# GpSimd's norm powers one row later, and ten, four, none and none of V's sixteen rows on VectorE in the routing's four steps

## The chip, the cores and the metric

One core of one Trainium2 chip runs the whole program. The metric is the device time of one execution in microseconds, the median of several runs.

## The reference, cut to what matters

One layer of a streaming encoder works on 1024 prompt tokens and 128 sample tokens of width 1024: projections and two kinds of attention, then a sum over chosen experts, then a gate. The part that fills most of the time is the sum over experts:

```
def _peer(c, w_query, sub_keys, expert_u, expert_v):
    q = (c @ w_query).reshape(t, 8, 2, 128)
    s = einsum('thpd,pnd->thpn', q, sub_keys)
    s1, i1 = top_k(s[:, :, 0], 16); s2, i2 = top_k(s[:, :, 1], 16)
    cand = all 16*16 sums of s1 and s2
    top, sel = top_k(cand, 16)
    idx = i1 * 128 + i2 of the chosen
    g = softmax(top)
    act = gelu(einsum('td,thkd->thk', c, expert_u[idx]))
    return einsum('thk,thkd->td', g * act, expert_v[idx])
```

Each token takes 8 heads x 16 experts, so 128 rows of U and 128 rows of V, each of 1024 floats, out of tables of 16384 rows. `c` is the RMS-normed row that comes out of the attention (normed by heads first), a product with `w_out`, an addition to the input and a second norm.

## The kernel before, in words

The tokens stand in nine tiles of 128, one token on each partition. A tile has 128 **rows**: row r is one expert for each of the tile's tokens. GpSimd gathers the row of U with an indirect DMA (`gather_u`, L648) into one of four buffers, and the row of V (`gather_v`, L665), sixteen rows behind, into one of eight. VectorE multiplies the row of U with `c` and sums it (`dot`, L1579). Sixteen rows are a **step** (a head); after a step ScalarE takes the gelu and VectorE the coefficients (L1608). A row of V is then added in one of two ways, which the table `vector_rows(step)` sets: TensorE multiplies it with a diagonal matrix of the coefficients that ScalarE made (L1228, L845, two halves of 512 columns), or VectorE adds coefficient times row to an accumulator (`add_row`, L1593) just behind the next row's dot.

While a tile e gives its rows, the same engines prepare tile e+1: in its rows 0 to 63 the attention, in rows 64 to 127 the **routing**, which is steps 4 to 7 of the tile. Every engine's order is written by hand: `go(end)` writes the work of the rows up to `end`, and between two calls of it stands a piece of the routing. `route_at(e, k)` is row 64 + k of tiles 1 to 6 (in tiles 0 and 7 the 64 values of k are pressed into rows 80 to 127). Below, "row k" is counted so, from the start of the routing. In the kernel before, the routing's first twenty rows stand like this:

- k=2: VectorE squares the heads (`square_heads`, L1626 to L1628); GpSimd takes the power -0.5 (`power(t, 0)`, L637, 128x8).
- k=4: VectorE norms the heads (`norm_heads`, L1634, L1636); TensorE turns them (`turn_heads`, L783), ScalarE copies them out of PSUM (L1190).
- k=5 and k=7: TensorE makes the two halves of the product with `w_out` (`project_heads`, L788).
- k=10: VectorE adds them to the input and squares (`square_tokens`, L1643, L1646, L1648); GpSimd takes the second power (`power(t, 1)`, L637, 128x1).
- k=12: VectorE norms (`norm_tokens`, L1653), which gives the next tile's `c`.
- k=13 to k=18: TensorE turns it (`turn_tokens`, L783), makes the queries (`queries`, L788), turns and matches them (L815, L824), ScalarE copying in between.
- k=20: VectorE looks for the best scores (`best_sides`, L1658 and on), waiting for ScalarE's copy of them (L1206); rows 33 to 58 hold the rest of the choice.

GpSimd runs four rows ahead of VectorE, as far as the four buffers of U let it: `gather_u(r)` waits until the dot of row r-4 is done. A power is put behind the gathers of `U_RING` (4) more rows than the k of the squares that it needs. So `power(t, 1)` stands behind the gathers of row k=13. Engines take their instructions strictly in order, so a wait at the head of one holds everything behind it.

After the rows of the last tile begin (tile 8), the finish of each finished tile f goes on beside them, with two more norms (`norm_sum`, `norm_out`, L2071 and L2089) whose powers GpSimd takes in `root` (L699).

Of the kernel before, what the change touches and what calls it, by code (L numbers as in the profile page):

```python
# [15 lines left out]
TP = 8  # L16
# [23 lines left out]
HEADS, TOP, SIDE = 8, 16, 128  # L40
ROWS = HEADS * TOP
STEPS = HEADS * T
U_RING, V_RING, DIAGS = 4, 8, 4
# [15 lines left out]
def vector_rows(step):  # L59

    e, s = divmod(step, HEADS)
    if 0 < step < 5:
        return tuple(range(15))
    if step < 8:
        return ((1, 3, 5, 7, 9, 11, 13), (5, 11), ())[step - 5] if step else ()
    if step == STEPS:
        return (1, 3, 5, 7, 9, 11, 13)
    if e == TP:
        return (1, 3, 5, 8, 11, 13) if s == 0 else (7, 8, 10, 11, 13, 14) if s == 1 else (1, 3, 5, 7, 9, 11, 13)
    if e == TP - 1 and 0 < s < 6:  # L70
        return (7, 9, 10, 11, 13, 14) if s == 1 else (1, 2, 4, 5, 7, 8, 10, 11, 13, 14)
    if e == TP - 1 and s >= 6:
        return (6, 13)
    if s == 0:
        return (2, 5, 8, 11, 14)
    if s == 1:
        return (7, 9, 11, 12, 14) if e > 4 else (7, 9, 11, 14)
    if s < 4:
        return (2, 5, 8, 11, 14) if e > 4 else (2, 6, 10, 14)
    return ((2, 6, 10, 14), (2, 6, 10, 13), (6, 13), ())[s - 4]  # L80


def attend_and_sum_experts(nc, const, ins, qk_turned, new_rows, heads, summed, y):
# [12 lines left out]
    with ExitStack() as ctx:  # L96
# [311 lines left out]
        def choices_made(t):  # L408

            return t + QUARTERS  # L410
# [220 lines left out]
        @block.gpsimd  # L631
        def _(pool):
            def power(t, n):

                width = (8, 1)[n]
                pool.wait_ge(mean_done, 2 * t + (n + 1))
                nc.gpsimd.tensor_tensor(stat[:, 2, 0:width], stat[:, 1, 0:width],  # L637
                                        const.minus_half.broadcast_to((P, width)), ALU.pow).then_inc(rstd_done, 1)

            def gather_u(r):  # L640
                e, at = divmod(r, ROWS)
                if e == 0 and at % (ROWS // QUARTERS) == 0:
                    pool.wait_ge(idx_done, at // (ROWS // QUARTERS) + 1)
                elif at == 0:
                    pool.wait_ge(idx_done, choices_made(e))
                if r >= U_RING:
                    pool.wait_ge(u_used, r - U_RING + 1)
                pool.indirect_dma_start(u_rows[r % U_RING][:, :], None, ins["expert_u"],  # L648
                                        bass.IndirectOffsetOnAxis(ap=idx_tile[:, e % 2, at:at + 1], axis=0)
                                        ).then_inc(u_in[r % U_RING], 16)  # L650

            def gather_v(g):
                e, at = divmod(g, ROWS)
                old = g - V_RING
                if g == 0:
                    for k in (KD, VD, KS, VS):
                        pool.wait_ge(rows_out[k], 16 * EARLY)
                    for n in range(4):
                        pool.wait_ge(turned_out[n], 16 * EARLY)
                    pool.wait_ge(p_mean_done, EARLY + 1)  # L660
                if old >= 0 and on_vector[old]:
                    pool.wait_ge(v_added, by_vector[old + 1])
                elif old >= 0:
                    pool.wait_ge(v_used, by_tensor[old + 1])
                pool.indirect_dma_start(v_rows[g % V_RING][:, :], None, ins["expert_v"],  # L665
                                        bass.IndirectOffsetOnAxis(ap=idx_tile[:, e % 2, at:at + 1], axis=0)
                                        ).then_inc(v_in[g % V_RING], 16)

            def power_input(t):
                pool.wait_ge(p_mean_done, t + 1)  # L670
                nc.gpsimd.tensor_tensor(p_stat[:, 2:3], p_stat[:, 1:2], const.minus_half, ALU.pow).then_inc(p_rstd_done, 1)

            row = [-ROWS]

            def go(end):
                for r in range(row[0], end):
                    if r >= 0:
                        gather_u(r)
                    if r >= TOP:
                        gather_v(r - TOP)  # L680
                    for t in range(2, T):
                        if halves_by(r - U_RING) // 2 <= USES * (t - 1) + 4 < halves_by(r - U_RING + 1) // 2:
                            power_input(t)
                row[0] = max(row[0], end)

            nc.gpsimd.memset(qd[:, :, :], 0.0).then_inc(cleared, 1)
            nc.gpsimd.memset(qs[:, :, :], 0.0).then_inc(cleared, 1)
            pool.wait_ge(filled, 1)
            power_input(0)
            power_input(1)  # L690
            for e in range(-1, TP):
                go(route_at(e, 2) + U_RING)
                power(e + 1, 0)
                go(route_at(e, 10) + U_RING)
                power(e + 1, 1)

            def root(n, count):
                pool.wait_ge(f_mean_done, count)
                nc.gpsimd.tensor_tensor(fstat[:, n, 2:3], fstat[:, n, 1:2], const.minus_half, ALU.pow  # L699
                                        ).then_inc(f_rstd_done, 1)  # L700

            for f in range(TP):
                go(ROWS * TP + TOP * f + 7)
                root(0, squares_in(f))
                go(ROWS * TP + TOP * f + 10)
                if f:
                    root(1, squares_out(f - 1))
                go(ROWS * TP + TOP * f + TOP)
            for g in range(ROWS * T - TOP, ROWS * T - 4):
                gather_v(g)  # L710
            root(1, squares_out(TP - 1))
            for g in range(ROWS * T - 4, ROWS * T):
                gather_v(g)
            root(0, squares_in(TP))
            root(1, squares_out(TP))

        @block.tensor
        def _(pe):
# [354 lines left out]
            for e in range(TP):  # L1073
                pe.wait_ge(scores_done, 4 * e + 4)
                if e < TP - 1:
                    for m in range(4):
                        attending_step(e, m)
                else:
                    attend_samples()
                t = e + 1  # L1080
                go(route_at(e, 4))
                turn_heads(t)
                go(route_at(e, 5))
                project_heads(t, 0)
                go(route_at(e, 7))
                project_heads(t, 1)
                go(route_at(e, 13))
                turn_tokens(t)
                go(route_at(e, 14))
                queries(t, 0)  # L1090
                go(route_at(e, 16))
                queries(t, 1)
                go(route_at(e, 17))
                turn_queries(t, 0)
                go(route_at(e, 18))
                match(t, 0)
                queries(t, 2)
                go(route_at(e, 21))
                turn_queries(t, 1)
                go(route_at(e, 22))  # L1100
                match(t, 1)
                queries(t, 3)
                go(route_at(e, 25))
                turn_queries(t, 2)
                go(route_at(e, 26))
                match(t, 2)
                go(route_at(e, 27))
                turn_queries(t, 3)
                go(route_at(e, 28))
                match(t, 3)  # L1110
                go(route_at(e, 32))
                go(route_at(e, 48))
                go(route_at(e, 64))
# [447 lines left out]
        def _(dve):  # L1561
# [416 lines left out]
            for e in range(-1, TP):  # L1978
# [6 lines left out]
                go(route_at(e, 1))  # L1985
                go(route_at(e, 2))
                square_heads(t)
                go(route_at(e, 4))
                norm_heads(t)
                go(route_at(e, 10))  # L1990
                square_tokens(t)
                go(route_at(e, 12))
                norm_tokens(t)
                if e < 0:
                    for g in range(QUARTERS):
# [96 lines left out]
            for f in range(TP):  # L2092
                go(ROWS * TP + TOP * f + 1)
                go(ROWS * TP + TOP * f + 2)
                if f:
                    add_gated(f - 1)
                go(ROWS * TP + TOP * f + 3)
                square_sum(f)
                go(ROWS * TP + TOP * f + 4)
                if f:  # L2100
                    square_out(f - 1)
                go(ROWS * TP + TOP * f + 6)
                norm_sum(f)
                go(ROWS * TP + TOP * f + 8)
                if f:
                    norm_out(f - 1)
                go(ROWS * TP + TOP * f + TOP)
# [114 lines left out]
```

## Time and profile before

| what | value |
|---|---|
| median of 3 runs | 4135.24 us (4115.4 to 4136.44) |
| the profiled execution's own time | 4120.1 us |
| its span, first to last instruction | 4118.3 us |
| mean granted TensorE clock | 0.922 |
| busy: PE, DVE, ACT, POOL | 80%, 71%, 29%, 67% |
| queue of the gathers (q0) | 1208.11 MB, 78.2% of the 16 engines' span |

PE is TensorE, DVE is VectorE, ACT is ScalarE, POOL is GpSimd. In a timeline a line has the start in us from the span's start, the duration in us, the engine, the line of the program, the operation, what it writes and reads, how many instructions were merged, and in brackets how long the engine stood idle before it and what ended that. One row of V on TensorE shows as four matmul records (x4). The granted clock is given as a share of 2.4 GHz.

### The profile page before, as it was taken

Reading aid. Unit: us, or ns where it says so; the run is one execution under the profiler, and the core shown is the slowest. Engines: PE = TensorE matmul, PEld = TensorE weight load, DVE = VectorE, ACT = ScalarE, POOL = GpSimd, SP = SyncE. Lnnn points to the kernel's source line nnn. Section 1 sums busy time; section 2 is a strip of 40 time slices with the busy share of each in tenths; the row PEclk is TensorE's granted clock in tenths of the full one; section 3 lists DMA queues with packets and bytes.
Section 4 is the critical chain, followed back from the end, with each engine's and each line's share of the span. In section 5 each row is a group of like instructions: output and inputs, shape, how many; then the busy total and the mean of one; then the engine's idle time right before and its main releaser. Section 6 shows DMA issues by size and latency. Waiting matters only on the chain.

```text
span 4118.3 us, 32609 instructions
## 1 busy us (share of the span) xinstructions
PE 3305.2 (80%) x9404; PEld 1584.9 (38%) x9404; DVE 2909.3 (71%) x5623; ACT 1179.8 (29%) x2269; POOL 2743.2 (67%) x2355
## 2 busy tenths in 40 slices
PE   7869996777978787888788778877888887868877
PEld 3434443333424333443344334433443342323333
DVE  2276764877687678768776877697768676687775
ACT  2312331143124213421353135213531342111121
POOL 0014544777777777777777777777777766567774
PEclk9989998988989999999999999999999998889999
DMA  5347779899999999999999999999999999899996
GB/s 199 103 138 268 264 266 368 312 384 383 340 362 377 354 347 362 364 345 366 355 371 338 360 361 354 335 357 364 353 357 358 357 376 386 315 331 379 380 373 235
DMA packets 452608, 1369.16 MB, mean 332 GB/s; under 512 B 47696, under 2 KB 118224, under 8 KB 451408
## 3 DMA queue, kind: packets, MB, share of 16 engines
q0 software_dynamic: 331776, 1208.11, 78.2%
q1 hardware_dynamic: 95312, 135.89, 9.3%
q10 hardware_dynamic: 25344, 23.07, 1.6%
q8 instruction: 79, 1.29, 0.1%
q14 instruction: 97, 0.79, 0.1%
HBM read 1338.57 MB, written 28.31 MB: 332 GB/s over the span
## 4 chain that ended last, share of the span: by engine, by line
PE 34%; POOL 28%; DMA 12%; DVE 11%; issue 11%; ACT 4%; ACTq 0%; SPq 0%; POOLq 0%; DVEq 0%
POOL u_ring L648 14%; POOL v_ring L665 14%; PE sum_ps L845 12%; PE z_ps L740 6%; PE z_ps L788 6%; DMA u_ring<-expert_u_in,idx_tile 6%; DMA v_ring<-expert_v_in,idx_tile 5%; DVE u_ring L1579 3%; PE sum_ps L740 2%; PE z_ps L878 2%; DVE neg_max L1775 1%; DVE arena L1673 1%; PE out_ps L905 1%; DMA arena<-g_ffn_in 1%; PE z_ps L1044 1%
## 5 line engine op out<-in xcount | busy, mean ns | idle before, releaser
L845 PE MATMUL sum_ps<-v_ring,diag 128*128 128x512 f32 x3196 | 1707.1, 670 | 569.6 <-DMA v_ring<-expert_v_in,idx_tile 422.1
L648 POOL DMA_INDIRECT u_ring<-expert_u_in,idx_tile x1152 | 1362.7, 1183 | 693.5 <-DVE dots L1579 338.5
L1579 DVE CUSTOM_DVE_ANT_0 u_ring<-u_ring,c_rows 128x1024 f32<-128x1024 f32 x1152 | 1406.1, 1226 | 589.8 <-DMA u_ring<-expert_u_in,idx_tile 577.6
L665 POOL DMA_INDIRECT v_ring<-expert_v_in,idx_tile x1152 | 1333.1, 1157 | 351.5 <-issue 324.5
L845 PEld LDWEIGHTS sum_ps<-v_ring,diag 128*128 128x128 f32 x3196 | 621.3, 210 | 1393.6 <-DMA v_ring<-expert_v_in,idx_tile 699.1
L1228 ACT ACTIVATE diag<-ident,coef 128x128 f32<-128x128 f32 x799 | 291.3, 396 | 648.6 <-PE sum_ps L845 578.8
L1593 DVE SCALAR_TENSOR_TENSOR acc<-v_ring,coef,acc 128x1024 f32<-128x1024 f32 x344 | 443.1, 1288 | 8.8 <-DMA v_ring<-expert_v_in,idx_tile 8.5
L788 PE MATMUL z_ps<-weights,arena 128*128 128x512 f32 x768 | 342.4, 599 | 3.3 <-ACT arena L1190 3.3
L740 PE MATMUL z_ps<-weights,arena 128*128 128x512 f32 x576 | 261.4, 605 | 7.3 <-DVE c_rows L1881 3.7
L788 PEld LDWEIGHTS z_ps<-weights,arena 128*128 128x128 f32 x768 | 146.5, 193 | 182.3 <-issue 175.7
L1319 ACT ACTIVATE arena<-z_ps,neg_max 128x128 f32<-128x128 f32 (+7 forms) x128 | 94.8, 741 | 373.0 <-DVE neg_max L1775 372.9
L1775 DVE TENSOR_REDUCE neg_max<-z_ps 128x1 f32<-128x128 f32 (+7 forms) x128 | 96.6, 755 | 140.1 <-PE z_ps L880 139.9
L893 PE MATMUL group_ps<-ident,arena 128*128 128x128 f32 x576 | 103.8, 291 | 104.6 <-ACT arena L1336 88.0
L905 PEld LDWEIGHTS out_ps<-arena 128*128 128x128 f32 x1088 | 148.6, 204 | 75.3 <-issue 62.3
L740 PE MATMUL sum_ps<-weights,v_ring 128*128 128x512 f32 x288 | 142.2, 649 | 20.7 <-ACT v_ring L1257 15.6
L740 PEld LDWEIGHTS z_ps<-weights,arena 128*128 128x128 f32 x576 | 107.9, 193 | 131.6 <-issue 120.1
L905 PE MATMUL out_ps<-arena 128*128 128x64 f32 x1088 | 144.1, 282 | 12.2 <-ACT arena L1336 12.0
L878 PE MATMUL z_ps<-arena,qd 128*128 128x512 f32 (+3 forms) x384 | 149.0, 497 | 1.9 <-ACT arena L1319 1.2
L1216 ACT ACTIVATE gelus<-dots 128x16 f32<-128x16 f32 x72 | 15.5, 216 | 441.3 <-DVE dots L1579 440.7
L1673 DVE FIND_INDEX8 arena<-arena 128x8 uint32<-128x128 f32 (+1 forms) x432 | 134.5, 329 | 0.0
L893 PEld LDWEIGHTS group_ps<-ident,arena 128*128 128x128 f32 x576 | 71.0, 151 | 154.7 <-ACT arena L1336 103.2
L1152 PE MATMUL z_ps<-weights 128*128 128x512 f32 x288 | 128.3, 600 | 0.7 <-ACT weights L1536 0.7
(192 smaller groups left out, 3024.2 us busy)
## 6 DMA issues: line engine op xcount, KB each, us to landing
u_ring<-expert_u_in,idx_tile POOLq DMA_INDIRECT x1152, 6.4
v_ring<-expert_v_in,idx_tile POOLq DMA_INDIRECT x1152, 6.4
weights<-w_in_in SPq DMA_DIRECT2D x6, 2048.0 KB, 16.7
u_ring<-w_query_in SPq DMA_DIRECT2D x16, 512.0 KB, 4.7
weights<-w_out_in SPq DMA_DIRECT2D x2, 4096.0 KB, 24.0
weights<-w_query_in SPq DMA_DIRECT2D x1, 8192.0 KB, 52.5
qk_turned<-arena ACTq DMA_DIRECT2D x24, 256.0 KB, 6.6
arena<-x_all_in SPq DMA_DIRECT2D x9, 512.0 KB, 6.9
```

The source lines that it names most:

```text
L648: pool.indirect_dma_start(u_rows[r % U_RING][:, :], None, ins["expert_u"], bass.IndirectOffsetOnAxis(ap=idx_tile[:, e % 2, at:at + 1], axis=0)
L665: pool.indirect_dma_start(v_rows[g % V_RING][:, :], None, ins["expert_v"], bass.IndirectOffsetOnAxis(ap=idx_tile[:, e % 2, at:at + 1], axis=0)
L740: mm = nc.tensor.matmul(bank, home.aT[:, k, :], w_in[:, k, g * W:(g + 1) * W], start=(k == 0), stop=(k == KC - 1))
L788: mm = nc.tensor.matmul(acc_ps[:, bank, :], inT[:, k, :], weights[:, k, half * W:(half + 1) * W], start=(k == 0), stop=(k == KC - 1))
L845: mm = nc.tensor.matmul(sum_ps[:, half * W:(half + 1) * W], diag[:, by_tensor[g] % DIAGS, :], v_rows[g % V_RING][:, half * W:(half + 1) * ...
L878: nc.tensor.matmul(z[:, a:a + w], q, kt.rearrange("p j k -> p (j k)")[:, a:a + w], start=True, stop=a + w < width)
L893: mm = nc.tensor.transpose(group_ps[:, (k - a) * P:(k - a + 1) * P], src[:, k * P:(k + 1) * P], const.ident)
L905: mm = nc.tensor.matmul(out_ps[:, 64 * h:64 * h + 64], weights_turned(i)[:, k * P:(k + 1) * P], v[:, k, 64 * (h % 2):64 * (h % 2) + 64], s ...
L1228: nc.scalar.mul(diag[:, j % DIAGS, :], const.ident, coef[:, (step - 1) % 2, g % TOP:g % TOP + 1]).then_inc(diag_done, 1)
L1579: nc.vector.tensor_tensor_reduce(row, row, c_rows[e % 2][:, :], 1.0, 0.0, ALU.mult, ALU.add, dots[:, s % 2, r % TOP:r % TOP + 1]).then_inc ...
L1593: nc.vector.scalar_tensor_tensor(acc[:, :], row, weight, acc[:, :], ALU.mult, ALU.add).then_inc(v_added, 1)
L1673: last = nc.vector.max_index(found[:, m, 8 * half:8 * half + 8], vals[:, m, 8 * half:8 * half + 8], src[:, m, :])
```

## The change

The last line of `vector_rows`, which holds for the four steps of the routing in tiles 1 to 6, gives VectorE other rows of V: ten in the first of them in place of four, four (other ones) in the second in place of four, none in the third in place of two, none in the fourth as before. In every tile the powers go one row later on GpSimd, `norm_heads` on VectorE goes from k=4 to k=5, TensorE's `turn_heads` from 4 to 5 and the first half of the product from 5 to 6, and `norm_tokens` from 12 to 13. In the finish, `root(0)`, `norm_sum` and `norm_out` go one row later.

```
-    return ((2, 6, 10, 14), (2, 6, 10, 13), (6, 13), ())[s - 4]
+    return ((1, 2, 4, 5, 7, 8, 10, 11, 13, 14), (1, 3, 5, 7), (), ())[s - 4]
...
             for e in range(-1, TP):
-                go(route_at(e, 2) + U_RING)
+                go(route_at(e, 2) + U_RING + 1)
                 power(e + 1, 0)
-                go(route_at(e, 10) + U_RING)
+                go(route_at(e, 10) + U_RING + 1)
                 power(e + 1, 1)
...
-                go(ROWS * TP + TOP * f + 7)
+                go(ROWS * TP + TOP * f + 8)
                 root(0, squares_in(f))
...
-                go(route_at(e, 4))
+                go(route_at(e, 5))
                 turn_heads(t)
-                go(route_at(e, 5))
+                go(route_at(e, 6))
                 project_heads(t, 0)
                 go(route_at(e, 7))
                 project_heads(t, 1)
...
                 square_heads(t)
-                go(route_at(e, 4))
+                go(route_at(e, 5))
                 norm_heads(t)
                 go(route_at(e, 10))
                 square_tokens(t)
-                go(route_at(e, 12))
+                go(route_at(e, 13))
                 norm_tokens(t)
...
-                go(ROWS * TP + TOP * f + 6)
+                go(ROWS * TP + TOP * f + 7)
                 norm_sum(f)
-                go(ROWS * TP + TOP * f + 8)
+                go(ROWS * TP + TOP * f + 9)
                 if f:
                     norm_out(f - 1)
```

TensorE in the routing's first step, from the turned heads (L783 of `mix`) to the turned tokens (L783 of `c_rows`); L788 are the halves of the product, and each "L845 x2" is one row of V:

```order
 L783 MATMUL z_ps<-ident,mix 128x128 x8
-L845 MATMUL sum_ps<-v_ring,diag 128x512 x2
-L788 MATMUL z_ps<-weights,arena 128x512 x8
-L845 MATMUL sum_ps<-v_ring,diag 128x512 x2
-L788 MATMUL z_ps<-weights,arena 128x512 x8
-L845 MATMUL sum_ps<-v_ring,diag 128x512 x10
+L788 MATMUL z_ps<-weights,arena 128x512 x8
+L845 MATMUL sum_ps<-v_ring,diag 128x512 x2
+L788 MATMUL z_ps<-weights,arena 128x512 x8
+L845 MATMUL sum_ps<-v_ring,diag 128x512 x4
 L783 MATMUL z_ps<-ident,c_rows 128x128 x8
```

The row of V ahead of the first half is gone, one still stands between the halves, and behind the second stand two rows in place of five.

VectorE behind `square_tokens`, up to `norm_tokens` (L1653); the two lines of L1579 are one dot, L1593 is a row of V:

```order
 L1579 ISA dots 128x1
 L1593 SCALAR_TENSOR_TENSOR acc<-v_ring,coef,acc 128x1024
+L1579 ISA u_ring,dots<-u_ring,c_rows 128x1024
+L1579 ISA dots 128x1
+L1593 SCALAR_TENSOR_TENSOR acc<-v_ring,coef,acc 128x1024
 L1653 SCALAR_TENSOR_TENSOR c_rows<-mix,rstat,arena 128x1024
 L1579 ISA u_ring,dots<-u_ring,c_rows 128x1024
```

The norm now stands behind one more dot and one more row of V.

GpSimd ahead of a power (L637); the same shift, one pair of gathers, holds for both powers of each tile:

```order
 L648 DMA u_ring<-expert_u_in,idx_tile 128x1024
 L665 DMA v_ring<-expert_v_in,idx_tile 128x1024
+L648 DMA u_ring<-expert_u_in,idx_tile 128x1024
+L665 DMA v_ring<-expert_v_in,idx_tile 128x1024
 L637 TENSOR_TENSOR rstat<-rstat,minus_half 128x8
 L648 DMA u_ring<-expert_u_in,idx_tile 128x1024
```

Each power now stands behind the gathers of one more row; for the second one of a tile that row is k=14.

## Rows read from the trace of the kernel before

**Rows 1.** The page: the span, and VectorE's additions of V as a group.

```profile
span 4118.3 us, 32609 instructions
...
L1593 DVE SCALAR_TENSOR_TENSOR acc<-v_ring,coef,acc 128x1024 f32<-128x1024 f32 x344 | 443.1, 1288 | 8.8 <-DMA v_ring<-expert_v_in,idx_tile 8.5
```

**Rows 2.** Who waited for whom: us in total, times, longest us.

```profile
POOL rstat L637 <- DVE rstat L1648: 73.5, 9, 21.0
...
DVE arena L1658 <- ACT arena L1206: 69.1, 16, 19.0
...
DVE mix L1643 <- PE z_ps L788: 49.8, 7, 12.2
...
DVE weights L2089 <- POOL fstat L699: 18.4, 8, 2.8
```

**Rows 3.** Stretches of tile 3: its steps 4 and 6, and one stretch of low clock.

```profile
core 0: us, PE busy (x) PEld busy (x) DVE busy (x) ACT busy (x) POOL busy (x), PEclk, DMA share, GB/s
1794.71:1849.61 54.90, 48.62 (x122) 22.85 (x121) 30.65 (x48) 7.21 (x17) 39.26 (x36) 0.91 0.92 339
...
1900.70:1945.14 44.44, 30.24 (x57) 10.25 (x56) 42.68 (x132) 5.51 (x15) 34.95 (x32) 0.92 0.98 381
...
1808.32:1815.14 6.82, 6.12 (x13) 3.45 (x14) 4.48 (x7) 0.59 (x1) 5.30 (x6) 0.50 1.04 406
```

**Rows 4.** Timeline of TensorE in tile 3, the routing's first step.

```profile
1809.02 3.78 PE L845 MATMUL sum_ps<-v_ring,diag 128*128 128x512 f32 x4 [5.85 <-DMA v_ring<-expert_v_in,idx_tile]
1812.60 1.92 PE L783 MATMUL z_ps<-ident,mix 128*128 128x128 f32 x8
...
1816.44 7.03 PE L788 MATMUL z_ps<-weights,arena 128*128 128x512 f32 x16
...
1831.89 8.75 PE L845 MATMUL sum_ps<-v_ring,diag 128*128 128x512 f32 x20
1840.47 1.04 PE L783 MATMUL z_ps<-ident,c_rows 128*128 128x128 f32 x8
...
1843.07 7.03 PE L788 MATMUL z_ps<-weights,arena 128*128 128x512 f32 x16
```

**Rows 5.** Timeline of VectorE in the same stretch, to the first search.

```profile
1809.68 0.69 DVE L1636 SCALAR_TENSOR_TENSOR mix<-arena,sub_gain 128x512 f32<-128x512 f32 x1
1811.09 1.23 DVE L1579 CUSTOM_DVE_ANT_0 u_ring<-u_ring,c_rows 128x1024 f32<-128x1024 f32 x1 [0.72 <-DMA u_ring<-expert_u_in,idx_tile]
...
1832.16 1.22 DVE L1643 TENSOR_TENSOR mix<-arena,z_ps 128x1024 f32<-128x1024 f32 x1 [6.31 <-PE z_ps L788]
...
1834.75 1.22 DVE L1579 CUSTOM_DVE_ANT_0 u_ring<-u_ring,c_rows 128x1024 f32<-128x1024 f32 x1
...
1838.24 1.30 DVE L1653 SCALAR_TENSOR_TENSOR c_rows<-mix,rstat,arena 128x1024 f32<-128x1024 f32 x1
1839.46 1.21 DVE L1579 CUSTOM_DVE_ANT_0 u_ring<-u_ring,c_rows 128x1024 f32<-128x1024 f32 x1
...
1865.40 0.87 DVE L1658 MAX8 arena<-arena 128x8 f32<-128x128 f32 x4 [4.65 <-ACT arena L1206]
```

**Rows 6.** Timeline of GpSimd: the second power of tile 3, and its last wait.

```profile
1834.92 1.48 POOL L637 TENSOR_TENSOR rstat<-rstat,minus_half 128x1 f32<-128x1 f32 x1 [5.79 <-DVE rstat L1648]
1836.59 1.38 POOL L648 DMA_INDIRECT u_ring<-expert_u_in,idx_tile  x1 [0.19 <-issue]
1838.28 0.93 POOL L665 DMA_INDIRECT v_ring<-expert_v_in,idx_tile  x1 [0.30 <-issue]
1839.52 1.97 POOL L648 DMA_INDIRECT u_ring<-expert_u_in,idx_tile  x1 [0.31 <-issue]
...
1980.74 0.94 POOL L648 DMA_INDIRECT u_ring<-expert_u_in,idx_tile  x1 [0.86 <-DVE dots L1579]
```

**Rows 7.** Timeline of ScalarE in tile 3: the copies of turned heads and turned queries.

```profile
1814.55 1.01 ACT L1190 COPY arena<-z_ps 128x1024 f32<-128x1024 f32 x1 [10.94 <-PE z_ps L783]
...
1862.17 0.59 ACT L1202 COPY arena<-group_ps 128x512 f32<-128x512 f32 x1 [1.99 <-PE group_ps L815]
```

**Rows 8.** Timeline of TensorE in tile 0: the first half of the queries.

```profile
693.15 10.02 PE L788 MATMUL z_ps<-weights,arena 128*128 128x512 f32 x16 [1.10 <-ACT arena L1190]
```

More of the change, by code:

```diff
@@ L79, in vector_rows @@
         return (2, 5, 8, 11, 14) if e > 4 else (2, 6, 10, 14)
-    return ((2, 6, 10, 14), (2, 6, 10, 13), (6, 13), ())[s - 4]
+    return ((1, 2, 4, 5, 7, 8, 10, 11, 13, 14), (1, 3, 5, 7), (), ())[s - 4]
 def attend_and_sum_experts(nc, const, ins, qk_turned, new_rows, heads, summed, y):
@@ L691, in _ @@
             for e in range(-1, TP):
-                go(route_at(e, 2) + U_RING)
+                go(route_at(e, 2) + U_RING + 1)
                 power(e + 1, 0)
-                go(route_at(e, 10) + U_RING)
+                go(route_at(e, 10) + U_RING + 1)
                 power(e + 1, 1)
@@ L702, in _ @@
             for f in range(TP):
-                go(ROWS * TP + TOP * f + 7)
+                go(ROWS * TP + TOP * f + 8)
                 root(0, squares_in(f))
@@ L1080, in _ @@
                 t = e + 1
-                go(route_at(e, 4))
+                go(route_at(e, 5))
                 turn_heads(t)
-                go(route_at(e, 5))
+                go(route_at(e, 6))
                 project_heads(t, 0)
@@ L1987, in _ @@
                 square_heads(t)
-                go(route_at(e, 4))
+                go(route_at(e, 5))
                 norm_heads(t)
@@ L1991, in _ @@
                 square_tokens(t)
-                go(route_at(e, 12))
+                go(route_at(e, 13))
                 norm_tokens(t)
@@ L2101, in _ @@
                     square_out(f - 1)
-                go(ROWS * TP + TOP * f + 6)
+                go(ROWS * TP + TOP * f + 7)
                 norm_sum(f)
-                go(ROWS * TP + TOP * f + 8)
+                go(ROWS * TP + TOP * f + 9)
                 if f:
```

## The prediction

> **What bounds the kernel now.** I read the page first: 4118.3 us of span, in which VectorE adds 344 rows of V at 1.29 us each [rows 1]; own time of that execution 4120.1. Then the table of who waited for whom [rows 2]: GpSimd, which sets the pace with its pairs of gathers, lost 73.5 us in nine waits for the squares of L1648, ahead of a power; VectorE lost 69.1 us before the search L1658, waiting for ScalarE's copy, and 49.8 us at L1643, waiting for TensorE's product. So the routing's first two steps are bounded by a chain through all four engines, and its last two by GpSimd and VectorE together: in step 6 of tile 3 VectorE is busy 42.68 of 44.44 us, while in step 4 it is busy 30.65 of 54.90 [rows 3]. Third, the timelines of tile 3, which stands for the six middle tiles. There the chain runs: heads normed on VectorE until 1810.37 [rows 5], turned on TensorE at 1812.60 behind a row of V that came late [rows 4], copied by ScalarE at 1814.55 [rows 7], product in two halves, L1643 at 1832.16 after 6.31 us of waiting [rows 5], power at 1834.92 after 5.79 us of waiting [rows 6], norm L1653 at 1838.24 [rows 5], turned at 1840.47, queries from 1843.07 [rows 4], and at last the search L1658 at 1865.40 after 4.65 us of waiting [rows 5]. In what follows S is the start of L1643, 1832.16. A row of V costs TensorE 8.75/5 = 1.75 us at the high clock [rows 4].
>
> **What the change does, part by part (us for each of six tiles, later is +).** VectorE takes ten rows of V in step 4 in place of four, four in step 5 as before, none in step 6 in place of two: four more in all, so TensorE has 4 x 1.75 = 7.0 us less to do and VectorE 4 x 1.29 = 5.2 us more. Four of the six additional ones of step 4 stand ahead of k=10; they cost 4 x 1.29 = 5.16 us and lie in the 6.31 us that VectorE waits there [rows 5], so I cost them at nothing; if the wait were gone they would cost that 5.16.
>
> (a) Up to L1643. The norm of the heads goes behind one more dot. That dot starts at 1811.09, when its row of U has landed [rows 5], takes 1.23, and the two halves of the norm (2 x 0.69, the second being the row shown) end at 1813.7. TensorE was free for the turn at 1812.60 [rows 4], so +1.1. The row of V that stood between the turn and the first half is gone: from 1812.60 to 1816.44 it took 3.84; without that row it is the turn's 1.92, the copy's 1.01 [rows 7] and two short handovers of some 0.05, 3.03, so -0.8. Together +0.3. But TensorE now idles longer before the turn. What idleness does is in the rows: after 5.85 us without work a row of V took 3.78 instead of 1.75, and the stretch to 1815.14 shows a granted clock of 0.50, which is 1.2 GHz, and the turn of heads in it takes 1.92 where that of the tokens takes 1.04 [rows 3, 4]. In tile 0, after a stretch of that kind, half a product took 10.02 instead of 7.03 [rows 8]. So the first half may cost up to +3.0 more; TensorE's rows of V ahead are fewer now, which lengthens the low stretch, but the turn itself starts the clock's return as before. I take 1.2 of the 3.0. a = **+1.5** (-0.8 to +3.3).
>
> (b) From S to the turned tokens. The second power now stands behind the gathers of k=14, and that gather of U waits for the dot of row k=10, which ends at 1835.97, S+3.8 [rows 5]. Before, the power ran from S+2.8 to S+4.2 [rows 6]. Now come first a gather of U from S+4.1 (up to S+5.8 if it is held as the one of 1.97 us), one of V (0.93), and the power (1.48), with a handover of 0.3 between: ready at S+7.6 to S+8.9. The norm L1653 began at S+6.08; behind one more dot (1.22) and one more row of V (1.29) it is ready at S+8.6. It takes 1.30, so the turn starts at S+9.9 to S+10.2 instead of S+8.31: +1.6 to +1.9. What waits behind the late power is only gathers, whose buffers are not free yet in any case. b = **+1.8** (+1.5 to +2.5).
>
> (c) From the turned tokens to the search. Before, five rows of V (8.75) filled TensorE from S to the turn [rows 4]; now two do, which end at about S+3.4, and then TensorE has nothing for 6.4 us. That is longer than the 5.85 us behind which the low clock showed. At the low clock the turn costs 1.92 - 1.04 = 0.9 more, the first half of the queries up to 10.02 - 7.03 = 3.0 more [rows 4, 8]: 0 to +3.9, and I take +2.8, nearer the upper end since both rows that show it follow a shorter or equal idleness. On the other side two rows of V leave TensorE's path: the one behind the turn, which covered the copy (2.60 from turn to queries becomes 1.04 + 1.01 + 0.1 = 2.15: -0.45), and the one of k=17, of which I count half, -0.9, as it partly covers a copy. The copies behind it (0.59, [rows 7]) stay. c = 2.8 - 1.35 = **+1.45** (-1.35 to +2.55).
>
> (d) Step 6 has two rows less on VectorE, at most -2 x 1.28 = -2.56. VectorE is busy 42.68 of 44.44 us there [rows 3], but a gather at the end of this stretch waits only 0.86 for its dot [rows 6], so GpSimd follows close behind its own limit, and part of what VectorE gains GpSimd cannot use. I take **-1.0** (-2.56 to 0).
>
> (e) Behind the search stand two rows of V within four rows instead of one, while VectorE catches up: **+0.3** (0 to +1.29).
>
> Per tile 1.5 + 1.8 + 1.45 - 1.0 + 0.3 = +4.05; six tiles **+24.3**.
>
> (f) Tiles 0 and 7 have the powers a row later as well, with no change in V: b without its row of V, about +2 each (0 to +3.5), **+4**.
>
> (g) The finish. VectorE waited 18.4 us in eight waits for GpSimd's root ahead of L2089 [rows 2]; one row more lets that be covered, but the gathers end the same, so I take **-1** (-5 to 0).
>
> Sum: 24.3 + 4 - 1 = +27.3; 4120.1 becomes 4147.4. The median of the three runs, 4135.24, stands 15.1 above the profiled execution, so on its scale 4162.5: I say **4162**, +0.65%. A measurement of this kernel can tell about 0.5% from no change, 20.7 us here.
>
> **A rule weighed.** Where a gather of U starts just behind a dot, as the one at 1839.52 behind the dot of 1839.46, it takes 1.97 us instead of the usual 0.94: it lasts until the dot ends [rows 5, 6]. A gather of V that started at 1838.28, 0.04 us after L1653, which also reads two arrays, took 0.93: it was not held [rows 5, 6]. The sum therefore counts no such hold for added rows of V. The Trainium skill, page "SBUF — State Buffer", section "Who interferes with whom", says that a VectorE instruction with two inputs in SBUF and a GpSimd instruction that reads SBUF exclude each other for the whole of whichever came first. By that rule, which the first pair of rows bears out and the second does not, each added row of V could hold a gather; that is the fourth case below.
>
> **The rivals.**
> B, no change. The delays happen, but two rows of V are enough to keep TensorE's clock: a = +0.3, b = +1.8, c = -1.35, d = -1.0, e = +0.3, in sum +0.05 per tile, with f and g +3.3: 4120.1 + 3.3 + 15.1 = 4138.5. For it: the idle 5.85 us of before cost little beyond the row that followed. Against: the tile 0 row of 10.02 us [rows 8].
> C, faster. The place is step 6: if VectorE alone sets the pace there, two rows less give the whole -2.56; with a = -0.84 (the heads' norm meets a TensorE that is late anyway), b + c = +0.15 and e = 0 it is -3.25 per tile, -19.5 in six, with f = +4 and g = -5, -20.5: 4114.7. It decides once the chain of (b) is late by less than the 2.56 that step 6 gives. For it: VectorE busy 96% in step 6 [rows 3]; against: the gather there waits 0.86 [rows 6].
> D, slower still: the added rows of V hold the gathers. 4 x 6 x 1.28 = 30.7 on top of the forecast: 4193.
>
> **How the numbers follow.** The forecast has 0.43: that the power is late is certain from the order of the work, how the clock answers is not. B 0.28, C 0.21, D 0.08. Forecast: 4162, by itself from 4145 to 4180 (a and c between taken clocks of about half and all). Of these cases faster by over 0.5% comes from most of C: 0.17. Slower by over 0.5%: about six sevenths of the forecast's 0.43, and D: 0.45. Within: 0.38. The range 4108 to 4192 takes in C with its own spread and D's lower half.
>
> **What would show it.** In the profile of the changed kernel: the start of the turned tokens some 10 us behind L1643 instead of 8.31, with TensorE idle for over 5 us ahead of it and a granted clock of 0.50 in it; the wait at L1643 as long as before or longer in sum with the dots that fill it; the wait at L1658 longer; the power of 128x1 no longer waiting on L1648, but the gather ahead of it on a dot; the waits of L2089 for the root gone. The forecast is wrong if TensorE's clock is 1.00 from S to the queries (then B), if step 6 becomes shorter by about 2.5 us in each tile while the wait at L1658 does not grow (then C), or if gathers that meet L1593 take 2 us instead of 0.94 (then D).

## The result and the profile after

The changed kernel takes 4159.91 us (median of 6 runs, 4143.19 to 4169.57), the kernel before beside it 4133.97 (median of 6): ratio 1.0077, 95% interval 1.0058 to 1.0096. Forecast were 4162 and a kernel slower by 0.65%. A second set of runs of the same two kernels gave 1.0076 (1.0056 to 1.0096).

The page of the changed kernel, its own time 4143.19 us, the lines that answer to [rows 1]:

```profile
span 4141.4 us, 32417 instructions
...
L1593 DVE SCALAR_TENSOR_TENSOR acc<-v_ring,coef,acc 128x1024 f32<-128x1024 f32 x368 | 473.7, 1287 | 8.5 <-DMA v_ring<-expert_v_in,idx_tile 8.4
```

24 rows of V more, as counted. Who waited for whom, the changed kernel, against [rows 2]:

```profile
POOL u_ring L648 <- DVE dots L1579: 430.9, 166, 22.3
...
DVE arena L1658 <- ACT arena L1206: 90.4, 10, 19.2
...
DVE mix L1643 <- PE z_ps L788: 52.0, 7, 9.8
...
POOL rstat L637 <- DVE rstat L1648: 21.2, 1, 21.2
```

GpSimd no longer waits for the squares ahead of the second power (73.5 us before, now only the one of the first tile); the wait stands one gather earlier, as a wait for a dot, which grew by 92 us in the same list (338.5 before). The wait at the search grew from 69.1 to 90.4 us. In VectorE's own list the wait for the root ahead of L2089 fell from 18.4 to 2.0:

```profile
DVE weights L2089 <- POOL fstat L699: 2.0, 4, 0.7
```

Timeline of TensorE in tile 3 of the changed kernel, against [rows 4]; here S, the start of L1643, is 1832.24:

```profile
1809.77 3.78 PE L845 MATMUL sum_ps<-v_ring,diag 128*128 128x512 f32 x4 [11.69 <-DMA v_ring<-expert_v_in,idx_tile]
1813.52 1.80 PE L783 MATMUL z_ps<-ident,mix 128*128 128x128 f32 x8
1816.42 7.13 PE L788 MATMUL z_ps<-weights,arena 128*128 128x512 f32 x16 [1.10 <-ACT arena L1190]
...
1831.97 3.60 PE L845 MATMUL sum_ps<-v_ring,diag 128*128 128x512 f32 x8
1842.03 1.97 PE L783 MATMUL z_ps<-ident,c_rows 128*128 128x128 f32 x8 [6.46 <-DVE c_rows L1653]
1845.10 9.12 PE L788 MATMUL z_ps<-weights,arena 128*128 128x512 f32 x16 [1.10 <-ACT arena L1190]
```

Two rows of V, then 6.46 us of nothing, then a turn of 1.97 us where it was 1.04, and a first half of the queries of 9.12 where it was 7.03. The granted clock of these stretches, first of the kernel before (S to the turn, turn to the end of the first half), then the same two of the changed kernel:

```profile
1832.16:1840.47 8.31, 8.31 (x20) 3.56 (x19) 8.24 (x11) 1.21 (x3) 4.74 (x4) 1.00 0.59 209
1840.47:1850.10 9.63, 9.63 (x30) 4.84 (x29) 5.43 (x10) 1.23 (x2) 7.80 (x7) 1.00 0.84 281
```

```profile
1832.24:1842.03 9.79, 3.33 (x9) 1.14 (x7) 9.72 (x14) 0.00 (x0) 4.87 (x5) 0.84 0.36 116
1842.03:1854.22 12.19, 11.09 (x25) 5.65 (x26) 7.92 (x12) 1.23 (x2) 9.75 (x9) 0.71 0.89 302
...
1842.03:1844.00 1.97, 1.97 (x8) 1.57 (x8) 1.97 (x3) 0.00 (x0) 1.89 (x1) 0.50 0.81 270
```

The columns are those of [rows 3]; the last row is the turn alone, all of it at 0.50, the lower of the two levels (1.2 GHz). VectorE is busy 9.72 of the 9.79 us from S to the turn: its own order sets that stretch. Its timeline there, against [rows 5], and GpSimd's power, against [rows 6]:

```profile
1832.24 1.22 DVE L1643 TENSOR_TENSOR mix<-arena,z_ps 128x1024 f32<-128x1024 f32 x1 [5.91 <-PE z_ps L788]
...
1840.70 1.27 DVE L1653 SCALAR_TENSOR_TENSOR c_rows<-mix,rstat,arena 128x1024 f32<-128x1024 f32 x1
...
1868.75 0.87 DVE L1658 MAX8 arena<-arena 128x8 f32<-128x128 f32 x4 [8.97 <-ACT arena L1206]
```

```profile
1836.33 1.68 POOL L648 DMA_INDIRECT u_ring<-expert_u_in,idx_tile  x1 [7.85 <-DVE dots L1579]
1838.32 0.94 POOL L665 DMA_INDIRECT v_ring<-expert_v_in,idx_tile  x1 [0.30 <-issue]
1839.28 0.72 POOL L637 TENSOR_TENSOR rstat<-rstat,minus_half 128x1 f32<-128x1 f32 x1
...
1871.16 1.74 POOL L648 DMA_INDIRECT u_ring<-expert_u_in,idx_tile  x1 [5.61 <-DVE dots L1579]
```

The power is ready at S+7.8, the norm starts at S+8.5, the search at S+36.5. The last row is where the chain's delay reaches GpSimd: a wait of 5.61 us for the dot behind the search, 2.50 before.

Steps of all kernels (what each one changes stands in the next section), us, each from its first gather of U to that of the next step, mean of tiles 1 to 6; and the mean time from L1643 to the turn of tokens and to the search:

| kernel | step 4 | 5 | 6 | 7 | sum | S to turn | S to search |
|---|---|---|---|---|---|---|---|
| before | 54.1 | 48.9 | 46.7 | 48.6 | 198.3 | 8.3 | 33.4 |
| changed | 56.3 | 52.2 | 45.7 | 48.4 | 202.7 | 9.8 | 36.8 |
| changed, again | 57.1 | 51.8 | 46.5 | 48.6 | 203.9 | 9.8 | 36.5 |
| table alone | 53.0 | 50.1 | 45.6 | 48.6 | 197.3 | 7.4 | 33.7 |
| order alone | 55.1 | 49.0 | 47.6 | 48.3 | 200.0 | 9.1 | 34.2 |
| filled | 56.4 | 49.0 | 46.0 | 48.9 | 200.2 | 9.8 | 33.6 |
| power and norm back | 55.3 | 50.3 | 45.6 | 48.7 | 199.9 | 7.4 | 33.8 |
| heads back | 54.8 | 51.7 | 46.0 | 48.9 | 201.4 | 9.8 | 36.4 |
| step 6 back | 56.4 | 51.9 | 47.1 | 48.5 | 203.8 | 9.8 | 36.5 |
| four rows | 53.8 | 48.4 | 45.7 | 48.5 | 196.5 | 6.6 | 32.3 |
| four rows, row 6 | 53.3 | 48.4 | 45.5 | 49.0 | 196.2 | 6.8 | 32.3 |
| power alone back | 56.7 | 52.0 | 45.7 | 48.7 | 203.1 | 9.8 | 36.5 |
| norm alone back | 57.2 | 51.3 | 45.6 | 49.0 | 203.0 | 9.0 | 36.2 |
| finish back | 57.1 | 52.3 | 44.9 | 48.9 | 203.2 | 9.8 | 36.9 |

The loss stands in steps 4 and 5 of the six middle tiles, 5.5 us per tile; step 6 gives back 1.0 and step 7 0.2. That leaves +4.3 us per tile, 26 us, and in the second profile +5.6, 34 us.

### The profile page after: what moved, and what is told of

Read it like the earlier page. It is cut to its first block, busy times and chain, and to the rows that moved or that the text cites. A ratio compares the mean times of both kernels' runs of the same rounds, so it can differ in the third digit from the quotient of the medians.

```text
span 4141.4 us, 32417 instructions
## 1 busy us (share of the span) xinstructions
PE 3276.4 (79%) x9308; PEld 1569.8 (38%) x9308; DVE 2939.3 (71%) x5647; ACT 1171.0 (28%) x2245; POOL 2738.9 (66%) x2355
## 3 DMA queue, kind: packets, MB, share of 16 engines
q8 instruction: 78, 1.28, 0.1%
## 4 chain that ended last, share of the span: by engine, by line
PE 37%; POOL 21%; DVE 14%; DMA 14%; issue 9%; ACT 4%; ACTq 0%; SPq 0%; DVEq 0%; POOLq 0%
PE sum_ps L845 12%; POOL v_ring L665 11%; POOL u_ring L648 10%; PE z_ps L788 8%; DMA u_ring<-expert_u_in,idx_tile 6%; PE z_ps L740 6%; DMA v_ring<-expert_v_in,idx_tile 4%; DVE u_ring L1579 4%; PE sum_ps L740 2%; PE z_ps L878 2%; DVE neg_max L1775 1%; DVE acc L1593 1%; DVE arena L1673 1%; PE out_ps L905 1%; DMA arena<-g_ffn_in 1%
## 5 line engine op out<-in xcount | busy, mean ns | idle before, releaser
L845 PE MATMUL sum_ps<-v_ring,diag 128*128 128x512 f32 x3100 | 1634.9, 662 | 545.5 <-DMA v_ring<-expert_v_in,idx_tile 420.3
L648 POOL DMA_INDIRECT u_ring<-expert_u_in,idx_tile x1152 | 1343.2, 1166 | 776.6 <-DVE dots L1579 430.9
L1579 DVE CUSTOM_DVE_ANT_0 u_ring<-u_ring,c_rows 128x1024 f32<-128x1024 f32 x1152 | 1407.9, 1227 | 573.3 <-DMA u_ring<-expert_u_in,idx_tile 562.1
L665 POOL DMA_INDIRECT v_ring<-expert_v_in,idx_tile x1152 | 1352.1, 1174 | 351.0 <-issue 318.3
L845 PEld LDWEIGHTS sum_ps<-v_ring,diag 128*128 128x128 f32 x3100 | 594.9, 207 | 1339.1 <-DMA v_ring<-expert_v_in,idx_tile 692.4
L1593 DVE SCALAR_TENSOR_TENSOR acc<-v_ring,coef,acc 128x1024 f32<-128x1024 f32 x368 | 473.7, 1287 | 8.5 <-DMA v_ring<-expert_v_in,idx_tile 8.4
L788 PE MATMUL z_ps<-weights,arena 128*128 128x512 f32 x768 | 364.0, 630 | 15.9 <-ACT arena L1190 14.3
L740 PE MATMUL z_ps<-weights,arena 128*128 128x512 f32 x576 | 261.0, 604 | 7.3 <-DVE c_rows L1881 3.7
L788 PEld LDWEIGHTS z_ps<-weights,arena 128*128 128x128 f32 x768 | 153.1, 203 | 206.2 <-issue 185.2
L1190 ACT COPY arena<-z_ps 128x1024 f32<-128x1024 f32 x18 | 18.2, 1013 | 386.6 <-PE z_ps L783 386.6
```

Source lines behind the costliest of these rows:

```text
L740: mm = nc.tensor.matmul(bank, home.aT[:, k, :], w_in[:, k, g * W:(g + 1) * W], start=(k == 0), stop=(k == KC - 1))
L788: mm = nc.tensor.matmul(acc_ps[:, bank, :], inT[:, k, :], weights[:, k, half * W:(half + 1) * W], start=(k == 0), stop=(k == KC - 1))
L845: mm = nc.tensor.matmul(sum_ps[:, half * W:(half + 1) * W], diag[:, by_tensor[g] % DIAGS, :], v_rows[g % V_RING][:, half * W:(half + 1) * ...
L1579: nc.vector.tensor_tensor_reduce(row, row, c_rows[e % 2][:, :], 1.0, 0.0, ALU.mult, ALU.add, dots[:, s % 2, r % TOP:r % TOP + 1]).then_inc ...
L1593: nc.vector.scalar_tensor_tensor(acc[:, :], row, weight, acc[:, :], ALU.mult, ALU.add).then_inc(v_added, 1)
```

## The experiments

Each ratio is to the kernel before, run beside it on the same chip; the runs of one set stand together.

**First set: the change's two parts alone, the clock, and the second norm.** e1_table is the kernel before with the changed last line of `vector_rows`; e2_order the changed kernel with that line as before.

> The changed table of V rows alone, every piece of work at its old row. Theory (late chain, then a slow TensorE clock behind the idle stretch): the norm L1653 waits for one more row of V only, so the turn of tokens starts 8.7 us behind L1643 instead of 9.8; TensorE is idle for about 5.2 us ahead of it instead of 6.5, so the clock may fall in some tiles only. About 4140 us (4131 to 4149), a third of the loss. Rival (the rows of V that VectorE takes in addition hold gathers or dots): the whole loss is here, 4160 us.

> The shifted order alone, with the old table of V rows. Theory: the second power is late as in the changed kernel (about 0.7 us ready 7.8 us behind L1643), the turn of tokens starts some 9.2 us behind L1643, but five rows of V fill TensorE until 8.75 us, so its clock stays at 2.4 GHz and the queries' first half takes 7.03 us; about +0.9 us per tile there, up to +1 from the norm of heads, and some from tiles 0 and 7: 4146 us (4138 to 4152). Rival (the order alone, through the gather ahead of the power): the whole loss, 4160 us.

e3_fill, on the changed kernel's `add_rows` on TensorE:

```
-                    for half in range(2):
+                    again = 4 if 8 < step < 8 * TP - 8 and step % HEADS == 4 and g % TOP == 12 else 1
+                    for half in [0, 1] * again:
```

> The changed kernel, in which TensorE adds row 12 of the routing's first step four times in tiles 1 to 6 (the sum is then another one): 5.3 us more of TensorE work in each of six tiles, just where TensorE had been idle for 6.5 us ahead of the turn of tokens. Theory (the idle stretch lets the clock fall, and that lengthens the turn from 1.04 to 1.97 and the queries' first half from 7.03 to 9.4 us): both go back to 1.04 and 7.0, the wait at L1658 falls from about 9 to about 5.8 us, and the time by up to 6 x 3.3 = 20 us, to 4140 (4138 to 4148), although TensorE does 32 us more. Rival (the clock costs nothing, the late norm alone sets the time): 4160 us or more.

e4_power_back, on the changed kernel:

```
-                go(route_at(e, 10) + U_RING + 1)
+                go(route_at(e, 10) + U_RING)
                 power(e + 1, 1)
...
-                go(route_at(e, 13))
+                go(route_at(e, 12))
                 norm_tokens(t)
```

> The changed kernel with the second power and the norm L1653 at their old rows (first power, norm of heads and finish stay shifted). Theory: the turn of tokens starts 8.7 us behind L1643 (one row of V more than before the change), 1.1 us sooner than in the changed kernel; TensorE is still idle for some 5 us, so the clock is between: 4145 us (4134 to 4153). Rival (what was lost lies in the norm of heads or in the finish): 4160 us.

Measured:

| run | ratio | 95% interval |
|---|---|---|
| e1_table | 0.9993 | 0.9976 to 1.0009 |
| e2_order | 1.0025 | 1.0011 to 1.0038 |
| e3_fill | 1.0019 | 1.0001 to 1.0038 |
| e4_power_back | 1.0025 | 1.0014 to 1.0036 |

The fill is the run that decides on the clock. Timeline of TensorE in its tile 3 (lines from 845 on are one higher), and the clock from S to the turn and from there to the end of the first half:

```profile
1831.83 8.75 PE L846 MATMUL sum_ps<-v_ring,diag 128*128 128x512 f32 x20
1841.89 1.10 PE L783 MATMUL z_ps<-ident,c_rows 128*128 128x128 f32 x8 [1.31 <-DVE c_rows L1654]
1844.09 7.13 PE L788 MATMUL z_ps<-weights,arena 128*128 128x512 f32 x16 [1.10 <-ACT arena L1191]
```

```profile
1832.10:1841.89 9.79, 8.48 (x21) 3.42 (x19) 9.72 (x14) 0.00 (x0) 4.87 (x5) 1.00 0.28 85
1841.89:1851.22 9.33, 8.23 (x25) 4.17 (x26) 7.03 (x9) 1.23 (x2) 7.50 (x7) 1.00 0.84 274
```

The turn starts 9.79 us behind L1643, exactly as in the changed kernel, so nothing of the lateness was taken away; only TensorE did 5.2 us more per tile. Turn and first half went back to 1.10 and 7.13, the search came 3.1 us sooner, step 5 fell from 52.2 to 49.0, and the ratio from 1.0077 to 1.0019. That the idle stretch costs some 3 us per tile through the clock is shown by this: without it 0.58 of the 0.77% come back.

The two parts alone sum to less than the whole: -0.07% and +0.25% against +0.77%. The order alone keeps five rows of V on TensorE ahead of the turn and its clock; the table alone keeps the norm early. Here the expectation failed: I had put one more row of V ahead of the norm in e1 and e4, but row 10 stood there in the old table too, so L1653 starts 6.1 us behind L1643 as before and the turn, no longer behind five rows on TensorE, at 7.4 in place of 8.3. The clock falls even so; tile 3 of e1:

```profile
1830.90 1.98 PE L845 MATMUL sum_ps<-v_ring,diag 128*128 128x512 f32 x4 [1.86 <-DMA v_ring<-expert_v_in,idx_tile]
1834.86 1.09 PE L783 MATMUL z_ps<-ident,c_rows 128*128 128x128 f32 x8 [1.97 <-DVE c_rows L1653]
1837.05 10.19 PE L788 MATMUL z_ps<-weights,arena 128*128 128x512 f32 x16 [1.10 <-ACT arena L1190]
```

and the granted clock in that turn and in that first half:

```profile
1834.86:1835.95 1.09, 1.09 (x8) 0.85 (x8) 1.09 (x3) 0.00 (x0) 1.09 (x1) 1.00 0.91 350
1837.05:1847.24 10.19, 10.19 (x17) 4.43 (x18) 7.37 (x12) 0.21 (x1) 8.35 (x7) 0.70 0.85 293
```

So the table gains 0.9 us at the turn and loses up to 3.2 behind it, and with what steps 4 and 6 gain it comes out even. Putting power and norm back in the changed kernel (e4) is worth 1.0077 - 1.0025 = 0.52%, some 21 us, though the first half of the queries still takes 8.9 us in the mean there: the lateness is worth about as much as the clock. If the two add up, they come to more than the whole loss of 0.77%, and other parts of the change gain; step 6 is one of them, 1.0 us per tile.

**Second set: the heads, step 6, and a table that keeps TensorE busy.** f0_change is the changed kernel itself.

> The changed kernel as it is, as the reference for the runs beside it: 1.0077 times the time of the kernel before, some 30 us; the wait at L1658 about 9 us in each of tiles 1 to 6, the turn of tokens 9.8 us behind L1643.

f1_heads_back, on the changed kernel, beside `norm_heads` back from 5 to 4:

```
-                go(route_at(e, 2) + U_RING + 1)
+                go(route_at(e, 2) + U_RING)
...
-                go(route_at(e, 5))
+                go(route_at(e, 4))
                 turn_heads(t)
-                go(route_at(e, 6))
+                go(route_at(e, 5))
```

> The changed kernel with the first power, the norm of heads, the turn of heads and the first half of the product at their old rows. Theory (term a: the turn of heads starts later, and TensorE idles longer ahead of it, so the half product takes 9 to 10 us in four tiles of six): about 2 us less per tile, ratio to the kernel before 1.0045 (1.002 to 1.006). Rival (term a is covered by gathers, the loss lies behind L1643 alone): as the changed kernel, 1.0077.

f2_step6 has `(1, 3, 5, 7), (6, 13), ()` in the changed table's last three places.

> The changed kernel with the two rows of V of the routing's third step back on VectorE. Theory (term d: they cost 1 us per tile, since GpSimd follows close behind): 6 us more than the changed kernel, ratio to the kernel before 1.009; the third step 46.7 us in the mean in place of 45.7. Rival (VectorE alone sets the pace there): 15 us more, 1.0114. Rival (nothing lost there): 1.0077.

f3_four_rows, on the kernel before:

```
-    return ((2, 6, 10, 14), (2, 6, 10, 13), (6, 13), ())[s - 4]
+    return ((1, 2, 4, 5, 7, 8, 13), (1, 3, 5, 7), (), ())[s - 4]
```

> The order of the kernel before, with a table that takes rows 1, 2, 4, 5, 7, 8 and 13 in the first step (four rows, 9 to 12, left to TensorE between L1643 and the turn of tokens: 7.0 us), rows 1, 3, 5, 7 in the second, none behind. Theory (it is TensorE's idleness that takes back what the table gives): TensorE ends its four rows 7.0 us behind L1643, the norm is ready at 7.4, the turn starts then in place of 8.3, with the clock at 2.4 GHz and queries of 7.03; -0.9 there, -0.45 behind, -0.8 ahead of the first half, -1 in the third step: 3.1 us per tile, 4116 where the kernel before takes 4134, ratio 0.9955 (0.994 to 0.998). Rival (the clock is not what took the table's gain back): as the table alone, 0.9993.

| run | ratio | 95% interval |
|---|---|---|
| f0_change | 1.0076 | 1.0056 to 1.0096 |
| f1_heads_back | 1.0048 | 1.0030 to 1.0065 |
| f2_step6 | 1.0074 | 1.0052 to 1.0096 |
| f3_four_rows | 0.9965 | 0.9952 to 0.9978 |

The heads' shift is worth 0.28%, 11.5 us or 1.9 per tile. The two intervals overlap a little, but the steps show it too, all of it in step 4 (57.1 to 54.8): the first half of the product takes 7.5 us in the mean in place of 8.5. Step 6 with its two rows back takes 47.1 us in place of 46.5 and 45.7 in the two profiles of the changed kernel; the 6 us that this would make lie inside both intervals, so the total doesn't settle term d. The four-row table is faster than both kernels: the turn starts at S+6.6, with no idle ahead of it, the first half of the queries takes 7.13 us in each of the six tiles, and GpSimd waits behind the search for over 2 us in one of them only, where it did in all six.

**Third set: power or norm, the halves, and the finish.** g1_power_only_back and g2_norm_only_back each make one of the two edits of e4_power_back. g3_row6_too is f3_four_rows with row 6 on VectorE as well:

```
-    return ((1, 2, 4, 5, 7, 8, 13), (1, 3, 5, 7), (), ())[s - 4]
+    return ((1, 2, 4, 5, 6, 7, 8, 13), (1, 3, 5, 7), (), ())[s - 4]
```

g4_finish_back is the changed kernel with the three places of the finish (`root(0)`, `norm_sum`, `norm_out`) one row earlier again.

> The changed kernel with the second power alone at its old row, the norm L1653 still one row later. Theory (the norm starts at the later of two times: the power, ready 7.8 us behind L1643, and VectorE's own order, 8.5 us): the order binds, so the norm still starts 8.5 and the turn of tokens 9.8 us behind L1643, and nothing comes back: 1.0076 (1.006 to 1.009). Rival (the power's new row alone is the cause): as with both back, 1.003.

> The changed kernel with the norm L1653 alone at its old row, the second power still one row later. Theory (the later of two times): VectorE is ready 6.1 us behind L1643 and now waits for the power until 7.8, so the turn of tokens starts at 9.1 in place of 9.8 and the clock still falls: 0.7 us per tile back, 1.0066 (1.005 to 1.008). Rival (the norm's new row alone is the cause): as with both back, 1.003.

> The four-row table in the old order with row 6 on VectorE as well, so that no row of V stands between the halves of the product. Theory (the chain ahead of L1643 sets the remaining wait of the power): L1643 starts 1.6 us sooner per tile, 9.6 us less than the four-row table's kernel, ratio to the kernel before 0.9945 (0.993 to 0.9965). Rival (TensorE, emptier ahead of the turn, falls to the low clock in the product, or VectorE is late): no better than 0.9965.

> The changed kernel with the finish at its old rows. Theory (term g, the shift saves 1 us, 5 at most): 1.0078, no difference that can be told. Rival (the end of the changed kernel's profile, 5.4 us longer behind the start of the last tile, comes from that shift): 1.0063.

| run | ratio | 95% interval |
|---|---|---|
| g1_power_only_back | 1.0045 | 1.0029 to 1.0062 |
| g2_norm_only_back | 1.0049 | 1.0031 to 1.0068 |
| g3_row6_too | 0.9924 | 0.9910 to 0.9938 |
| g4_finish_back | 1.0065 | 1.0051 to 1.0078 |

g1 did in its trace what the theory says: VectorE in tile 3,

```profile
1843.92 1.22 DVE L1643 TENSOR_TENSOR mix<-arena,z_ps 128x1024 f32<-128x1024 f32 x1 [7.20 <-PE z_ps L788]
...
1852.34 1.28 DVE L1653 SCALAR_TENSOR_TENSOR c_rows<-mix,rstat,arena 128x1024 f32<-128x1024 f32 x1
...
1880.93 0.87 DVE L1658 MAX8 arena<-arena 128x8 f32<-128x128 f32 x4 [9.70 <-ACT arena L1206]
```

the norm still 8.4 us behind L1643 though the power was ready at 4.2, and steps 4 to 7 of 203.1 us, like the changed kernel's. But its time was 1.0045, below what I had allowed, and its interval only touches that of the changed kernel. Where the 0.2 to 0.3% would be I can't point to in the profile; this stays open. g2, at 1.0049, lies just outside the theory's range, between it and the rival, with the turn at S+9.0, as worked out. So neither shift alone is the whole; with both back, the turn comes 2.4 us sooner (e4).

g4 can't be told from the changed kernel (1.0065 is nearer to the rival's 1.0063, but the intervals overlap), nor does the stretch behind the start of the last tile tell the finish apart: 446 to 453 us with it at its old rows (before 446.4), 446 to 453 at the new ones (changed 451.8). The 5.4 us between the first two profiles are scatter.

g3 is the best version: 0.76% below the kernel before, its interval wholly below that of f3 in the set before it, and a little better than the best value of 0.993 that I had allowed. In the profiles only part of the step from f3 to g3 is seen (L1643 waits 3.60 in tile 3 in place of 5.59, steps 4 to 7 take 196.2 in place of 196.5 us); the profiled execution of g3, at 4112.6 us, is the slowest of its six, 16 above their median. TensorE in its tile 3:

```profile
1810.15 1.85 PE L783 MATMUL z_ps<-ident,mix 128*128 128x128 f32 x8
1813.10 14.00 PE L788 MATMUL z_ps<-weights,arena 128*128 128x512 f32 x32 [1.10 <-ACT arena L1190]
1826.94 7.03 PE L845 MATMUL sum_ps<-v_ring,diag 128*128 128x512 f32 x16
1833.80 1.04 PE L783 MATMUL z_ps<-ident,c_rows 128*128 128x128 f32 x8
1835.94 7.13 PE L788 MATMUL z_ps<-weights,arena 128*128 128x512 f32 x16 [1.10 <-ACT arena L1190]
```

Both halves of the product without a row between them, four rows of V right up to the turn, no idle, no slow product. Only in tile 6 does the first half of the product still take 9.2 us.

## Why the prediction was right

Predicted were +27.3 us; the medians moved by 25.9, the profiled executions by 23.1, and the medians of the second set by 33.4. The path that the prediction named is the one that the runs show: a late norm, an idle TensorE, a turn and a product at the lower clock. That the number came out to within 1.4 us is partly luck: steps 0 to 3 of tiles 1 to 6, which the change does not touch, took 1205.1 us in the profile before, 1196.4 and 1198.2 in the two of the changed kernel. Point by point, per middle tile:

- **(a), +1.5.** Undoing it gave back 1.9. From the start of step 4 to L1643 passed 44.3 us (45.1 in the second profile) where it had been 42.5. The turn of heads took 1.67 us in the mean, 1.42 before, and the first half of the product took 9.35, 10.18, 7.13, 7.13, 9.77 and 9.60 us in the six tiles (the two of 7.13 are those in which TensorE stood idle for less than 0.2 us just ahead of the turn; 1.0 to 4.5 in the others), 1.8 more than 7.03 in the mean where I had taken 1.2: mis-sized by 0.4 to 0.6.
- **(b), +1.8.** The turn starts at S+9.8 in all six tiles, +1.5, the low end of the range. VectorE's one more dot and one more row of V were what bound it (ready S+8.5), and not the power (S+7.8), as the change's name might suggest. The prediction's S+7.6 for the power was too early for its own terms, which give 8.1; the power took 0.72 in place of the 1.48 counted.
- **(c), +1.45.** The clock cost 0.9 at the turn and 2.35 at the first half in the mean, 3.3 where I took 2.8; of the two rows of V that left the path came 0.46 behind the turn and 0.78 ahead of the match. So +2.0. From S to the search b and c were to be +3.25 together and were 36.8 - 33.4 = +3.4. The row of 10.02 us, from which the upper end came, had not followed a shorter idleness, as the prediction says: it was 7.28 us ahead of a row of V and 2.11 more ahead of the turn (tile 0, last section).
- **(d), -1.0.** Step 6 went from 46.7 to 45.7, and 46.5 in the second profile. The sign is seen in the steps of all kernels (44.9 to 46.5 without the two rows, 46.7 to 47.6 with them), the total is not resolved. But the way was another. The gather of 1980.74 [rows 6], from which I judged step 6, lies in step 7. In step 6 no gather of the six tiles waited for a dot in the kernel before: 0.3 us lie between any two, and VectorE held nothing up through the buffers. What became shorter is the 32 gathers themselves, 37.0 us before, 36.0 now and 36.7 in the second profile; so the size came out about right, by a way that the prediction did not have.
- **(e), +0.3.** Not seen apart; it lies within what step 5 lost, 3.4 and 2.9 us.
- **(f), +4, and (g), -1.** The whole of tile 0 became 1.3 us longer, that of tile 7 1.1 shorter: the +4 was too much. The waits of L2089 went as foreseen, the finish moved by nothing that its scatter lets one see.

The terms a, c and f were off by a few us each and made up for one another; so the sum is better than its parts. Of the rivals, B (the clock holds) falls by the granted clock of 0.71 behind the turn and by the fill; C (step 6 alone gains 2.56) falls, since step 6 gained 1.0 or less and the wait at L1658 grew. D (added rows of V hold gathers) falls by its price, and not by its mechanism: 1152 gathers of each kind took 1362.7 and 1333.1 us before, 1343.2 and 1352.1 now, the same in sum though VectorE does 24 rows more, and the table alone, with the same 24 rows, takes no longer (0.9993).

The Trainium skill's page "SBUF — State Buffer", section "Who interferes with whom", would have a VectorE instruction with two inputs in SBUF exclude a GpSimd instruction that reads SBUF. The trace agrees for gathers, which read their indices (`idx_tile`), in one direction, and for dots and rows of V alike. The gather at 1836.33 took 1.68 us: the dot beside it ended at 1837.20, and 0.8 us later the gather did, as if it had begun there; the prediction had such a gather end with the dot. The gather at 1871.16 took 1.74 us, and this row of V was beside it, which ended at 1872.09, again 0.8 us before the gather:

```profile
1870.81 1.28 DVE L1593 SCALAR_TENSOR_TENSOR acc<-v_ring,coef,acc 128x1024 f32<-128x1024 f32 x1
```

In the changed kernel 57 gathers began beside a row of V that had 0.2 to 1.2 us left, and all took longer than 1.0 us; so did all 587 beside such a dot. Those that began with more than 1.2 us of it left were not held, beside rows of V (86 of 86) and dots (91 of 93) alike; the one of 1838.28, from which the prediction read that L1653 holds nothing, is of that kind. The other way round nothing is seen: L1593 is no longer (1.28 us) where a gather is under way. So the prediction's sum, which counts no such hold, was right only in total: beside rows of V the time of gathers beyond 0.94 grew by 10 us, from 34 to 44, where D had 30.7, and beside dots it fell by 11.

## What to carry to other kernels

Before moving work off TensorE, look at what it does just ahead of the next product on the critical chain: rows that fill it there can be worth more than the time they take, for without them the product itself gets slower. Moves that cost little alone (0.9993 and 1.0025) can cost more together (1.0077), so test each part and the whole. An instruction that must come early stands best right at its data: here the better table gives VectorE, in the first step, rows that it takes while waiting for the product, and leaves those between the product and the norm to TensorE.

## What was not expected of the hardware

The turn's own speed doesn't tell whether the product behind it will be slow. Behind 4.11 us of idleness (five tiles of e4) the turn took 1.87 to 1.97 us and the product 8.6 to 10.0; behind 1.97 us, and 1.86 ahead of one row of V before that (e1, above), the turn took 1.09, as at the high clock, and the product still 10.19; behind 1.31 (fill) 1.10 and 7.13. The kernel before had such a turn already, of 1.09 us and just ahead of the product of 10.02 [rows 8]; TensorE in its tile 0:

```profile
685.07 3.78 PE L845 MATMUL sum_ps<-v_ring,diag 128*128 128x512 f32 x4 [7.28 <-DMA v_ring<-expert_v_in,idx_tile]
690.95 1.09 PE L783 MATMUL z_ps<-ident,c_rows 128*128 128x128 f32 x8 [2.11 <-DVE c_rows L1653]
```

And the power of 128x1 took 1.48 us where it started just behind the start of a dot [rows 6] and 0.72 late in one, each time up to 0.43 us behind that dot's end, so that its later place gave back half of its time.
